# Three RMS norms moved behind the matrix products: the reciprocal root applied by VectorE as sums leave PSUM

## The chip, the cores and the metric

One core of one Trainium2 chip runs the kernel. The metric is the device time of one execution in microseconds (us), lower is better. Engines: PE (TensorE), DVE (VectorE), ACT (ScalarE), POOL (GpSimd); SP only issues DMAs. Each engine works through its own list of instructions in order.

## The reference, cut to what matters

Two layers on 528 tokens (16 meta tokens and 512) of width 1024. Each layer is a mixer with two branches (a diagonal state space "S5" and an RG-LRU) and then a feed-forward part: dense in layer 0, top 2 of 8 experts in layer 1. Every part begins with an RMS norm.

```
def rmsnorm(x, g):
    x32 = x.astype(jnp.float32)
    y = x32 * lax.rsqrt(jnp.mean(x32 * x32, axis=-1, keepdims=True) + EPS)
    return (y * g.astype(jnp.float32)).astype(x.dtype)
...
    for layer in range(DEPTH):
        hn = rmsnorm(hs, mix_norm[layer])
        z = hn @ w_in[layer]
        u_s5 = z[..., :o_x]
        x_lru = z[..., o_x:o_g]
        g_lru = z[..., o_g:o_m]
        gates = jax.nn.sigmoid(z[..., o_m:] + merge_bias[layer]).reshape(...)
        y_a = s5_branch(u_s5, ...) @ s5_w_proj[layer]
        y_b = rglru_branch(x_lru, g_lru, ...) @ lru_w_proj[layer]
        y = gates[:, :, 0, :] * y_a + gates[:, :, 1, :] * y_b
        hs = hs + y @ w_out[layer]
        hn = rmsnorm(hs, ffn_norm[layer])
        if layer % 2 == 0:
            hs = hs + swiglu(hn, dense_w_gate[j], dense_w_up[j], dense_w_down[j])
        else:
            f = moe_swiglu(hn, ...)
            hs = hs + f
    return rmsnorm(hs[:, N_META:], final_norm)
```

The root is one number per token; `g` is one number per channel. So `hn @ W` equals `(x*g) @ W` with each token's column multiplied by its root afterwards.

## The kernel before

**Layout.** Activations lie transposed: 8 tiles of 128 channels (partitions) by 528 tokens (`hs[:, m, :]`). A weight **unit** is 1024 columns, 512 KB: eight 128x128 blocks. SP loads it into one of three buffers `raw`, ACT rounds it to `wh` (`split_hi`), DVE subtracts to get the rest `wl` (`split_lo`), and PE makes three products for each block, `wh*xh`, `wh*xl`, `wl*xh`, where `xh` and `xl` are the activations split in the same way. The split of unit u+2 stands in step u of ACT's and DVE's lists, and ACT's split waits until PE has done unit u-1 (the same buffer). PSUM has two pairs of banks for sums, `acc[:, 0]` and `acc[:, 1]`, used in turn: unit u waits until the sums of unit u-2 were read (`acc_free`). `side` holds the small products.

**A norm.** `norm(i)`, i = 0 (mixer of layer 0), 1 (dense part), 2 (mixer of layer 1), 3 (experts). ACT squares `hs` into `hn`, PE sums the squares over channels (`add_squares`), ACT takes the root (L718), DVE the reciprocal (L1088), PE spreads it over the partitions (`spread_inverse`, L1626). Then for each of the 8 tiles DVE writes `hn = hs * g * root` (L1097), ACT rounds it to `xh` (L724), DVE writes `xl`. PE's first two units after a norm run interleaved, tile by tile, as `xl` comes (`first_units`, L1641).

**A mixer.** 28 steps k, one unit of `w_in` each: k = 0 to 3 are the S5 input (`u`), k = 4 to 11 alternate an LRU input (`x`) and an LRU gate (`g`), k = 12 to 27 are the merge gates. In every step ACT reads the sums out of PSUM and applies the function of the kind: Copy for u and x, Gelu for g, Sigmoid for gates. The S5 branch goes in eight groups b of three steps each (k = 3+3b, 4+3b, 5+3b), called part 0, 1 and 2 here:

- part 0: PE makes `taps` and transposes (L1685, L1689), ACT copies `taps` (L822), PE goes on (L1695); ACT then copies `m1`, `m1y`, and DVE builds `m3`, `m2`, `m2y`. It needs `m1t` of POOL.
- part 1: PE (L1708, L1709), then DVE's chain `rot`, `turned`, `cr`, `sr`.
- part 2: PE (L1716 to L1718), then ACT copies `ys` and issues 8 DMAs (L843).

Part 1 of group 0 also needs `uu`, which goes through device memory: each `u` step writes `u_d`, and at k = 4 ACT issues 8 loads of `uu` (L785). The LRU pairs q = 0 and 1 sit in groups 2 and 4: in part 0 `lru_pair` (ACT: tanh, exp, root; DVE between), in part 1 `lru_scan` and `lru_out` (DVE `ii`, two scans, `gg`, `ybl`; ACT `ybh`), and after them DVE's convolution of that step's `x` tile (`conv`, L1111 and L1113; k = 4, 6, 8, 10). The LRU's gate sigmoids (`gate_sigmoid`, `ra` and `ii`, L756) follow in ACT's list, and part 0 of group b waits on PE for those up to 2b-1.

**Start.** SP issues `cols`, the 8 tiles of x, then three units. ACT squares all eight tiles, then computes exp, sin and cos for the S5 constants; POOL makes the powers 2 to 8 of a complex number of 64 columns one after the other (`product`), then prepares `m1t`. DVE's list holds two blocks of small work in the first mixer, `turns` in step 0 and `softplus` in step 1 (`mixer(0, (turns, softplus))`, each behind that step's `split_lo`).

**Dense part.** 24 units of gate and up, 12 of down, twice. ACT applies Silu to the gate sums from PSUM (L890), DVE multiplies with the up sums from PSUM, ACT and DVE split the result (`fh`, `fl`).

Of the kernel before, what the change touches and what calls it, by code (L numbers as in the profile page):

```python
# [95 lines left out]
def build(nc, xT, W, cols_d, s5p, s5m, wg, rw, rb, fg, out, hs_d, u_d, y_d, xg_d, yg_d):  # L96
    ctx = ExitStack()
    with ctx:
# [77 lines left out]
        dt1 = place("dt1", [P, GB * P], at=f)  # L176

# [11 lines left out]
        ft = place("ft", [P, 2, T], at=f)  # L189
        f = [LR()[0] + 4 * 12 * T, LR()[1]]  # L190
# [111 lines left out]
        x_landed, small_landed = sem("x_landed"), sem("small_landed")  # L302
# [80 lines left out]

        def perm(x):

            return x.rearrange("p j c -> p c j")
# [89 lines left out]
        def _(pool):  # L476
# [23 lines left out]
            pool.wait_ge(prep_act, 4)  # L500
# [5 lines left out]
            def product(outr, outi, ar, ai, br, bi, x1=t1, x2=t2):  # L506

                tt(x1, ar, br, ALU.mult)
                tt(x2, ai, bi, ALU.mult)
                tt(x1, x1, x2, ALU.subtract)  # L510
                tt(x2, ar, bi, ALU.mult)
                tt(outi, ai, br, ALU.mult)
                tt(outi, outi, x2, ALU.add)
                link(g.tensor_copy(outr, x1))


            pool.wait_ge(prep_dve, 2)
# [10 lines left out]
            for k in range(2, L + 1):  # L528
                product(apr[:, k, :], api[:, k, :], apr[:, k - 1, :], api[:, k - 1, :], apr[:, 1, :], api[:, 1, :])
            for l in range(LAYERS):  # L530
# [13 lines left out]
                for r in range(2):  # L544
                    pool.dma_start(gw[:, r, :, :], wg[l, :, r, :, :]).then_inc(wg_landed, 16)  # L545
                for b in range(2):
                    pool.dma_start(pbuf[:, b, :, :], s5m[l, b, :, :, :]).then_inc(pb_landed[b], 16)
# [128 lines left out]
        def _(act):  # L676
# [23 lines left out]
            def square(i, m):  # L700
                if i == 0:
                    act.wait_ge(x_landed, 16 * DK)
                else:
# [7 lines left out]

            def norm(i):
                if i == 0:
                    act.wait_ge(const_ready, 1)
                    sqrt_table()
                act.wait_ge(ss_ready, i + 1)
# [5 lines left out]
                for m in range(DK):  # L722
                    act.wait_ge(hn_ready, i * DK + m + 1)
                    a.activation(xh[:, m, :], hn[:, m, :], ACT.Copy).then_inc(xh_ready, 1)  # L724

            def lru_pair(l, q):
# [3 lines left out]
                act.wait_ge(prep_dve, 4)  # L730
# [46 lines left out]
            def mixer(l):  # L777
                u0, a0 = mix_u[l], mix_acc[l]
                for k in range(U_IN):
                    split_hi(u0 + k + 2)  # L780
# [8 lines left out]
                    arrived(u0 + k)  # L789
                    src = acc[:, k % 2, :, 0:TH]  # L790
                    if kind == "u":
                        if l and m == 0:
                            act.wait_ge(hs_ready, hs_at_norm[2])
                        a.activation(uperm[:, m, :, :].rearrange("p j (b c) -> p b c j", b=2),
                                     src.rearrange("p b (c j) -> p b c j", j=L), ACT.Copy).then_inc(acc_free[k % 2], 1)
                        act.wait_ge(acc_free[k % 2], a0 + k // 2 + 1)
                        act.dma_start(u_d[8 * m:8 * m + 8].rearrange("g h j c -> (g h) (j c)"),
                                      uperm[:, m, :, :].rearrange("p j c -> p (j c)")).then_inc(u_out, 16)
                    elif kind == "x":
                        if m or l:  # L800
                            act.wait_ge(xc_ready, l * MT + m)
                        if m == 0:
                            act.wait_ge(const_ready, 3)
                        a.activation(halves(xpad[:, 3:3 + T]), src, ACT.Copy).then_inc(acc_free[k % 2], 1)

                    elif kind == "g":
                        a.activation(live(l, gg[:, m, :]), summed(l, acc[:, k % 2, :, :]), ACT.Gelu_apprx_tanh)\
                            .then_inc(acc_free[k % 2], 1)
                    else:
                        if m == 0:  # L810
                            act.wait_ge(xl_ready, xl_at_norm(2 * l) + DK)
                            if l:
                                act.wait_ge(hs_saved, 32)
                        a.activation(live(l, gates[:, m, :]), summed(l, acc[:, k % 2, :, :]), ACT.Sigmoid,
                                     bias=col("merge_bias", l, m)).then_inc(acc_free[k % 2], 1)
# [63 lines left out]
                square(2 * l + 1, DK - 1)  # L879

            def expert(l, u0, e, e_all):

                with act.Fori(0, 2 * FT // STEP) as it:
                    more = e * (U_FF // RING) + it * (STEP // RING)
                    for i in range(STEP // 2):
# [3 lines left out]
                        arrived(u, more)  # L889
                        a.activation(halves(gt[:, 0, :]), acc[:, 0, :, 0:TH], ACT.Silu).then_inc(acc_free[0], 1)  # L890
# [4 lines left out]
            def down(u0, e, last):  # L895
# [3 lines left out]
                for j in range(FT):  # L899
                    split_hi(u0 + 2 * FT + j + 2, more)  # L900
                    if last and j and (j - 1) % 3:
                        square(2, down_tile(j - 1))
                if last:
                    act.dma_start(hs_d[:, 0:DK - 1, :], hs[:, 0:DK - 1, :]).then_inc(hs_saved, 16)
                    square(2, DK - 1)

# [1155 lines left out]
```

## Time and profile before

| | |
|---|---|
| median of 3 runs | 1889.87 us (1882.42, 1889.87, 1890.69) |
| the profiled execution's own time | 1883.83 us |
| its span, first to last instruction | 1882.3 us |
| mean granted TensorE clock, as a share of full speed | 0.960 |
| PE busy | 1728.1 us, 92% of the span |
| DVE, ACT, POOL busy | 1006.2 us, 772.4 us, 481.2 us |

PE is the engine that is busy nearly throughout, so the time is what PE does and what it waits for. The other engines' idle time matters only where PE waits for them.

### The profile page before, as it was taken

The page shows a single profiled execution, that of the slowest core. Times are in us where ns is not written, and L with a number is a line of the kernel's source. Part 1 is how long each engine was busy: PE and PEld are TensorE (multiplying, and loading weights), DVE is VectorE, ACT ScalarE, POOL GpSimd, SP SyncE. Part 2 cuts the span into 40 slices and gives each one's busy share as a digit, 9 for nine tenths or more (in the row PEclk, how much of TensorE's full clock was granted, in tenths as well). Part 3 has the DMA queues.
Part 4 walks back from the last instruction along what each step waited for, and adds up shares of the span by engine and source line. Part 5 has one row for each costly group of instructions (what it writes and reads, how often), then busy time and mean ns, then how long its engine had stood idle before and what let it go on. Part 6 is the DMA issues. An engine that isn't in the chain of part 4 may idle for free.

```text
span 1882.3 us, 28818 instructions
## 1 busy us (share of the span) xinstructions
PE 1728.1 (92%) x11060; PEld 1541.1 (82%) x11060; DVE 1006.2 (53%) x1289; ACT 772.4 (41%) x964; POOL 481.2 (26%) x1201
## 2 busy tenths in 40 slices
PE   4699998999999999998898997997999999999993
PEld 3698898998999999998786886775788877877882
DVE  5547544634332233324365644636845866866885
ACT  4234424233222122223242424224744765765772
POOL 5878882002000000004577890001000000000001
PEclk9898999998999999998898999998999999999997
DMA  3521222247233322223512222406965976976994
GB/s 119 108 71 54 64 74 68 80 141 285 90 90 100 90 80 89 88 92 121 102 60 64 64 74 76 139 31 243 397 230 190 355 269 229 354 278 225 356 364 166
DMA packets 100217, 290.27 MB, mean 154 GB/s; under 512 B 28400, under 2 KB 28528, under 8 KB 99968
## 3 DMA queue, kind: packets, MB, share of 16 engines
q1 hardware_dynamic: 66960, 241.37, 37.3%
q0 software_dynamic: 9120, 32.02, 4.7%
q10 hardware_dynamic: 24016, 15.25, 3.9%
q8 instruction: 78, 1.28, 0.3%
q14 instruction: 43, 0.35, 0.1%
HBM read 260.09 MB, written 28.51 MB: 153 GB/s over the span
## 4 chain that ended last, share of the span: by engine, by line
PE 73%; DVE 6%; issue 5%; ACT 5%; POOL 4%; DMA 3%; ACTq 2%; SPq 0%; POOLq 0%; DVEq 0%
PE acc L1597 38%; PE acc L1855 7%; PE acc L1856 7%; PE acc L1857 7%; PE side L1597 2%; PE acc L1853 2%; PE side L1695 2%; PE acc L1854 2%; PE acc L1641 1%; ACTq L843 1%; DMA mraw<-in_W 1%; DMA uu<-u_d 1%; POOL pt L487 1%; ACT wh L693 1%; PE side L1901 1%
## 5 line engine op out<-in xcount | busy, mean ns | idle before, releaser
L1597 PE MATMUL acc<-xh,wh 128*128 128x264 f32 (+1 forms) x1600 | 379.9, 307 | 5.4 <-DVEq L1253 2.2
L1071 DVE TENSOR_TENSOR mwl<-mraw,mwh 128x1024 fp32r<-128x1024 f32 x288 | 337.6, 1220 | 73.0 <-ACT mwh L966 72.1
L1597 PE MATMUL acc<-xl,wh 128*128 128x264 f32 (+1 forms) x1600 | 373.7, 304 | 0.0
L1597 PE MATMUL acc<-xh,wl 128*128 128x264 f32 (+1 forms) x1600 | 372.2, 303 | 0.0
L1071 DVE TENSOR_TENSOR wl<-raw,wh 128x1024 fp32r<-128x1024 f32 x164 | 203.5, 1242 | 299.6 <-ACT wh L693 298.9
L966 ACT ACTIVATE mwh<-mraw 128x1024 fp32r<-128x1024 f32 x288 | 288.2, 1053 | 60.7 <-PE acc L1857 32.9
L1597 PEld LDWEIGHTS acc<-xh,wh 128*128 128x128 f32 x1600 | 260.5, 191 | 25.9 <-issue 11.9
L1597 PEld LDWEIGHTS acc<-xl,wh 128*128 128x128 f32 x1600 | 259.8, 191 | 9.2
L1597 PEld LDWEIGHTS acc<-xh,wl 128*128 128x128 f32 x1600 | 258.7, 191 | 10.2
L693 ACT ACTIVATE wh<-raw 128x1024 fp32r<-128x1024 f32 x164 | 172.2, 1051 | 178.1 <-PE acc L1597 142.5
L1855 PE MATMUL acc<-mwh,xth 128*128 128x512 f32 x432 | 171.3, 396 | 7.9 <-ACT ytok L1032 5.4
L1856 PE MATMUL acc<-mwh,xtl 128*128 128x512 f32 x432 | 168.9, 391 | 0.0
L1857 PE MATMUL acc<-mwl,xth 128*128 128x512 f32 x432 | 168.8, 391 | 0.0
L650 POOL DMA_DIRECT2D yg_d<-ytok x11 | 6.0, 542 | 522.1 <-ACT ytok L1032 518.5
L545 POOL DMA_DIRECT2D gw<-in_wg x4 | 2.2, 566 | 425.5 <-DVE hs L1286 425.2
L1855 PEld LDWEIGHTS acc<-mwh,xth 128*128 128x128 f32 x432 | 81.5, 189 | 27.4 <-issue 10.7
L1857 PEld LDWEIGHTS acc<-mwl,xth 128*128 128x128 f32 x432 | 81.5, 189 | 17.5
L1856 PEld LDWEIGHTS acc<-mwh,xtl 128*128 128x128 f32 x432 | 81.6, 189 | 16.4
L1855 PE MATMUL acc<-mwh,hth 128*128 128x512 f32 x216 | 85.9, 398 | 0.0
L1856 PE MATMUL acc<-mwh,htl 128*128 128x512 f32 x216 | 84.2, 390 | 0.0
L1857 PE MATMUL acc<-mwl,hth 128*128 128x512 f32 x216 | 84.2, 390 | 0.0
L1597 PE MATMUL acc<-fh,wh 128*128 128x264 f32 x384 | 78.8, 286 | 0.0
(384 smaller groups left out, 2911.1 us busy)
## 6 DMA issues: line engine op xcount, KB each, us to landing
mraw<-in_W SPq DMA_DIRECT2D x288, 512.0 KB, 5.5
raw<-in_W SPq DMA_DIRECT2D x164, 512.0 KB, 3.5
xg_d<-zero POOLq DMA_DIRECT2D x15, 512.0 KB, 9.9
yg_d<-ytok POOLq DMA_DIRECT2D x9, 512.0 KB, 3.7
xt<-xg_d POOLq DMA_DIRECT2D x8, 512.0 KB, 8.5
yg_d<-zero POOLq DMA_DIRECT2D x5, 512.0 KB, 20.8
hs<-in_xT SPq DMA_DIRECT2D x8, 264.0 KB, 4.9
u_d<-uperm ACTq DMA_DIRECT2D x8, 264.0 KB, 2.1
```

The costliest lines, as they stand in the source:

```text
L487: link(g.tensor_tensor(out, a, b, op))
L693: a.activation(wh[s][:, :], raw[s][:, :], ACT.Copy).then_inc(hi_ready[s], 1)
L843: act.dma_start(y_d[b * GB:(b + 1) * GB, :, j, :].rearrange("g h c -> h g c"), ys[j * GC:(j + 1) * GC, b % 2, :, :]).then_inc(y_out[b % 2] ...
L966: a.activation(mwh[w][:, :], mraw[j % RAWS][:, :], ACT.Copy).then_inc(wide_hi[w], 1)
L1071: return v.tensor_tensor(out, a, b, op)
L1597: ins = mm(out, w, x[:, t0:t1], start=first and i == 0, stop=last and i == 2)
L1695: ins = mm(out4, ident[:, at:at + P], taps[:, :].rearrange("p (g h) -> p g h", g=GB), start=True, stop=True)
L1853: ins = mm(out[0:HALF], hi[:, 0:HALF], mwl[w][:, cols], start=False, stop=False)
L1854: return ins if first else mm(out, hi, mwh[w][:, cols], start=False, stop=last)
L1855: mm(out, hi, mwh[w][:, cols], start=first, stop=False)
L1856: mm(out, lo, mwh[w][:, cols], start=False, stop=False)
L1857: return mm(out, hi, mwl[w][:, cols], start=False, stop=last)
```

## The change

It reorders the norms 0, 1 and 2, and does four things.

1. `xh` and `xl` are split from `hs * g` without the root: ACT writes `xh` with a scale per partition (`scaled_hi`), DVE `xl` in one instruction (`scaled_lo`). PE's first two units no longer wait for the norm; PE makes the sum of squares and the spreading inside `first_units`. ACT copies the spread root to SBUF once for each norm (`rsb_mix`, `rsb_ff`).
2. DVE takes every sum out of PSUM and multiplies it with that copy (`take` in the mixer). ACT's Gelu, Sigmoid and Silu then work in place in SBUF; its Copy for `u` and `x` is gone. In the dense part DVE has three multiplications for a pair of units where it had one.
3. The start: two units are loaded ahead of x, POOL's first loads of `gw` and `pbuf` move ahead of its computation, ACT does the small functions before it splits x, four squares go to DVE, and POOL makes the powers by doubling (3 rounds of 6 instructions on 64, 128 and 256 columns, where there were 7 rounds of 7 on 64).
4. `turns` and `softplus` stand in steps 1 and 2, each behind `split_lo` and `take` of its step.

Norm 3 and the experts stay as they were.

```
         @block.sync
             sp.dma_start(cols[:, :], cols_d).then_inc(small_landed, 16)
+            for u in range(2):
+                sp.dma_start(raw[u][:, :], W[u, :, :]).then_inc(raw_landed[u], 16)
             for m in range(DK):
-                sp.dma_start(hs[:, m, :], xT[:, m, :]).then_inc(x_landed, 16)
-            for u in range(RING):
-                sp.dma_start(raw[u][:, :], W[u, :, :]).then_inc(raw_landed[u], 16)
+                sp.dma_start(hs[:, m, :], xT[:, m, :]).then_inc(x_landed[m // 4], 16)
+            sp.dma_start(raw[2][:, :], W[2, :, :]).then_inc(raw_landed[2], 16)
...
+            n = 1
+            while n < L:
+                ar, ai = apr[:, 1:n + 1, :], api[:, 1:n + 1, :]
...
+                g.tensor_tensor(z1, ar, br, ALU.mult)
+                g.tensor_tensor(z2, ai, bi, ALU.mult)
+                g.tensor_tensor(z3, ar, bi, ALU.mult)
+                tt(z4, ai, br, ALU.mult)
+                g.tensor_tensor(apr[:, n + 1:2 * n + 1, :], z1, z2, ALU.subtract)
+                tt(api[:, n + 1:2 * n + 1, :], z3, z4, ALU.add)
+                n *= 2
...
         ACT
+            def scaled_hi(i, m):
+                name, layer = NORMS[i]
+                a.activation(xh[:, m, :], hs[:, m, :], ACT.Copy, scale=col(name, layer, m)).then_inc(xh_ready, 1)
             def norm(i):
...
+                elif i == 1:
+                    arrived(U_MIX - 1)
+                    scaled_hi(1, 0)
+                    square(1, DK - 1)
+                    for m in range(1, DK):
+                        scaled_hi(1, m)
                 act.wait_ge(ss_ready, i + 1)
                 w = quarter(i)
                 a.activation(rs[:, 0:w], side[:, 0, 0:w], ACT.Sqrt, scale=1.0 / D, bias=EPS)\
                     .then_inc(rms_ready, 1)
...
-                for m in range(DK):
-                    act.wait_ge(hn_ready, i * DK + m + 1)
-                    a.activation(xh[:, m, :], hn[:, m, :], ACT.Copy).then_inc(xh_ready, 1)
+                if i != 1:
+                    split_hi(mix_u[i // 2] + 2)
+                act.wait_ge(spread_ready, i + 1)
+                w = 2 * quarter(i)
+                a.activation(inverse(i)[:, :].rearrange("p (b c) -> p b c", b=2), side[:, 2:4, 0:w], ACT.Copy)\
+                    .then_inc(rsb_ready, 1)
...
             def mixer(l):
...
-                    arrived(u0 + k)
-                    src = acc[:, k % 2, :, 0:TH]
+                    if kind != "x":
+                        act.wait_ge(acc_free[k % 2], a0 + k // 2 + 1)
...
-                        a.activation(live(l, gg[:, m, :]), summed(l, acc[:, k % 2, :, :]), ACT.Gelu_apprx_tanh)\
-                            .then_inc(acc_free[k % 2], 1)
+                        a.activation(live(l, gg[:, m, :]), live(l, gg[:, m, :]), ACT.Gelu_apprx_tanh)\
+                            .then_inc(scaled_ready, 1)
...
         DVE
+            def scaled_lo(i, m):
+                dve.wait_ge(xh_ready, xh_at_norm(i) + m + 1)
+                name, layer = NORMS[i]
+                v.scalar_tensor_tensor(out=xl[:, m, :], in0=hs[:, m, :], scalar=col(name, layer, m),
+                                       in1=xh[:, m, :].bitcast(F32), op0=ALU.mult, op1=ALU.subtract).then_inc(xl_ready, 1)
...
+            def take(l, k):
+                kind, m = KIND[k]
+                rsb = rsb_mix[:, :]
+                dve.wait_ge(*((unit_done[use(mix_u[l] + k)[0]], use(mix_u[l] + k)[1] + 1)))
+                if k == 0:
+                    dve.wait_ge(rsb_ready, 2 * l + 1)
+                sums = acc[:, k % 2, :, :]
...
+                else:
...
+                    ins = tt(live(l, (gg if kind == "g" else gates)[:, m, :]), summed(l, sums), live(l, rsb), ALU.mult)
+                ins.then_inc(acc_free[k % 2], 1)
...
                 for k in range(U_IN):
                     split_lo(u0 + k + 2)
-                    if k < len(setup):
+                    take(l, k)
+                    if k in setup:
                         setup[k]()
...
-            mixer(0, (turns, softplus))
+            mixer(0, {1: turns, 2: softplus})
...
         PE, in first_units
                         if k == DK - 1:
                             ins.then_inc(unit_done[s], 1)
+                    if k == (3 if norm else 4):
+                        for m in range(DK - 2 if norm else 0, DK):
+                            add_squares(norm, m)
+                    if k == (5 if norm else 6):
+                        spread_inverse(norm)
```

**First place: DVE at the hand-over from step 10 to step 12 of layer 0's mixer.** `ybl` is the end of `lru_out`, `xc` is `conv`, `wl_61` the split of unit 13, `wl_62` that of unit 14, `m_75` the start of part 0 of group 3. Before:

```order
L1071 TENSOR_TENSOR gg<-gg,th 128x528 x2
L1071 TENSOR_TENSOR ybl<-gg,ybh 128x528 x2
L1111 TENSOR_SCALAR xc<-xpad,cols 128x528
L1113 SCALAR_TENSOR_TENSOR xc<-xpad,cols,xc 128x528 x3
L1071 TENSOR_TENSOR wl_61<-raw_55,wh_58 128x1024
L1071 TENSOR_TENSOR wl_62<-raw_56,wh_59 128x1024
L1168 SCALAR_TENSOR_TENSOR m_75<-ident,cols,side 128x128 x4
```

After the change:

```order
L1088 TENSOR_TENSOR gg<-gg,th 128x528 x2
L1088 TENSOR_TENSOR ybl<-gg,ybh 128x528 x2
L1159 TENSOR_SCALAR xc<-xpad,cols 128x528
L1161 SCALAR_TENSOR_TENSOR xc<-xpad,cols,xc 128x528 x3
L1088 TENSOR_TENSOR wl_61<-raw_55,wh_58 128x1024
L1088 TENSOR_TENSOR gg<-acc,rsb_mix 128x528
L1088 TENSOR_TENSOR wl_62<-raw_56,wh_59 128x1024
L1088 TENSOR_TENSOR gates<-acc,rsb_mix 128x528
L1216 SCALAR_TENSOR_TENSOR m_75<-ident,cols,side 128x128 x4
```

The two rows with `acc,rsb_mix` are new: the takes of steps 11 and 12. Each stands behind the split of its step.

**Second place: ACT at the same point.** `wh_58` is the split of unit 13, `gg` the Gelu of step 11, `ra` an LRU gate, `wh_59` the split of unit 14, `gates` the sigmoid of step 12. Before:

```order
L746 ACTIVATE ybh<-gg 128x528 x2
L693 ACTIVATE wh_58<-raw_55 128x1024
L807 ACT_TABLE_LOAD
L807 ACTIVATE gg<-acc 128x528
L838 ACTIVATE ys<-side 128x264
L843 DMA y_d<-ys 16x4x66 x8
L756 ACT_TABLE_LOAD
L756 ACTIVATE ra<-side,cols 128x528
L693 ACTIVATE wh_59<-raw_56 128x1024
L814 ACTIVATE gates<-acc,cols 128x528
L822 ACTIVATE taps<-side 128x64
```

After the change:

```order
L776 ACTIVATE ybh<-gg 128x528 x2
L705 ACTIVATE wh_58<-raw_55 128x1024
L826 ACT_TABLE_LOAD
L826 ACTIVATE gg<-gg 128x528
L853 ACTIVATE ys<-side 128x264
L858 DMA y_d<-ys 16x4x66 x8
L786 ACT_TABLE_LOAD
L786 ACTIVATE ra<-side,cols 128x528
L705 ACTIVATE wh_59<-raw_56 128x1024
L829 ACTIVATE gates<-gates,cols 128x528
L837 ACTIVATE taps<-side 128x64
```

ACT's list is the same but for the source: `gg` and `gates` now read what DVE has written, not PSUM.

**Third place: DVE at the start of layer 0's mixer, after the change.** `uperm` are the takes of steps 1, 2 and 3; `p_ang` is the first row of `turns`, `spt_136` the first of `softplus`. The 50 or so small rows that follow each are left out here.

```order
L1088 TENSOR_TENSOR wl_60<-raw_54,wh_57 128x1024
L1088 TENSOR_TENSOR uperm<-acc,rsb_mix 128x66x8
L1088 TENSOR_TENSOR p_ang<-p_cos 128x64
...
L1088 TENSOR_TENSOR wl_61<-raw_55,wh_58 128x1024
L1088 TENSOR_TENSOR uperm<-acc,rsb_mix 128x66x8
L1405 TENSOR_SCALAR spt_136<-spt_137 128x8
...
L1088 TENSOR_TENSOR wl_62<-raw_56,wh_59 128x1024
L1088 TENSOR_TENSOR uperm<-acc,rsb_mix 128x66x8
L1216 SCALAR_TENSOR_TENSOR m_75<-ident,cols,side 128x128 x4
```

Before, no row of DVE between these small blocks read PSUM; now the sums of steps 2 and 3 leave only behind them.

## Rows read from the trace of the kernel before

**Rows 1.** The page: busy us, share of the span and instructions of each engine.

```profile
PE 1728.1 (92%) x11060; PEld 1541.1 (82%) x11060; DVE 1006.2 (53%) x1289; ACT 772.4 (41%) x964; POOL 481.2 (26%) x1201
```

**Rows 2.** Waits of PE over the whole program: us in total, times, longest.

```profile
PE side L1695 <- ACT taps L822: 6.1, 7, 2.4
```

**Rows 3.** Timeline of PE at the start: the very first product, and the first of unit 2.

```profile
32.36 0.78 PE L1641 MATMUL acc<-xh,wh 128*128 128x264 f32 x2 [2.37 <-DVE xl L1071]
...
47.41 0.51 PE L1597 MATMUL acc<-xh,wh 128*128 128x264 f32 x2 [0.51 <-ACT uperm L794]
```

**Rows 4.** The chain that ended last, 4 to 92 us: start, duration, what.

```profile
4.95 6.82 DMA hs<-in_xT
...
54.29 1.24 DVE wl L1071
...
70.67 3.32 PE side L1695 x16
...
78.19 8.39 DMA uu<-u_d
```

**Rows 5.** Timeline of DVE: first row of `turns`, last row of `softplus`.

```profile
42.37 0.34 DVE L1071 TENSOR_TENSOR p_ang<-p_cos 128x64 f32<-128x64 f32 x1
...
60.20 0.22 DVE L1366 TENSOR_SCALAR sp8n<-spt 128x8 f32<-128x8 f32 x1
```

**Rows 6.** The chain around norms 1 and 2: last unit before it, first units after it.

```profile
425.39 6.06 PE acc L1597 x48
...
439.24 14.25 PE acc L1641 x96
...
862.00 6.06 PE acc L1597 x48
...
875.91 13.65 PE acc L1641 x90
```

**Rows 7.** Durations of forms, by line: ns minimum/median/maximum, first and last start.

```profile
L794 ACT ACTIVATE uperm<-acc x8: 1136/1140/1187, 46.2 to 902.8; 128x528 f32<-128x528 f32 x8
...
L1071 DVE TENSOR_TENSOR ft<-gt,acc x24: 700/704/705, 455.5 to 794.5; 128x528 f32<-128x528 f32 x24
```

**Rows 8.** Timeline, layer 0, steps 11 to 12: ACT, then DVE, then PE.

```profile
165.50 0.61 ACT L807 ACTIVATE gg<-acc 128x528 f32<-128x528 f32 x1
166.42 3.65 ACTq L843 DMA_DIRECT2D y_d<-ys  x8
171.47 0.70 ACT L756 ACTIVATE ra<-side,cols 128x528 f32<-128x528 f32 x1
...
167.84 1.22 DVE L1071 TENSOR_TENSOR wl<-raw,wh 128x1024 fp32r<-128x1024 f32 x1
...
172.32 1.04 PE L1685 MATMUL side<-c,m1t 128*128 128x16 f32 x8 [0.21 <-ACT ra L756]
...
173.88 2.00 PE L1695 MATMUL side<-taps,ident 128*128 128x64 f32 x16
```

**Rows 9.** Timeline, layer 0, steps 17 to 18: DVE, then PE.

```profile
226.25 1.26 DVE L1071 TENSOR_TENSOR wl<-raw,wh 128x1024 fp32r<-128x1024 f32 x1 [0.23 <-ACT wh L693]
...
232.68 3.60 PE L1695 MATMUL side<-taps,ident 128*128 128x64 f32 x16 [2.42 <-ACT taps L822]
```

**Rows 10.** Timeline of PE, layer 1, steps 11 to 12.

```profile
1006.38 1.86 PE L1685 MATMUL side<-c,m1t 128*128 128x16 f32 x8 [6.15 <-ACT ra L756]
...
1008.96 3.51 PE L1695 MATMUL side<-taps,ident 128*128 128x64 f32 x16
```

**Rows 11.** The chain at the end of layer 0's mixer: first unit after `y1l`.

```profile
317.16 8.07 PE acc L1597 x48
```

**Rows 12.** Windows: each engine's busy us, TensorE's granted clock, DMA share, GB/s.

```profile
155.00:168.00 13.00, 10.60 (x48) 9.29 (x49) 12.72 (x17) 4.41 (x6) 12.59 (x19) 0.61 0.15 43
```

**Rows 13.** Timeline of POOL in layer 1 beside DVE's `wl` (986.23 to 987.62) and `rot`.

```profile
986.50 1.26 POOL L580 TENSOR_TENSOR pt<-api,by 128x64 f32<-128x64 f32 x1
987.73 0.28 POOL L579 TENSOR_TENSOR pt<-apr,bx 128x64 f32<-128x64 f32 x1
```

More of the change, by code:

```diff
@@ L176, in build @@
         dt1 = place("dt1", [P, GB * P], at=f)
+        f[0] = start + 4 * 15 * T
+        rsb_mix = place("rsb_mix", [P, T], at=f)
         LR = shared(4 * (14 * T + T + 3 + 8))
@@ L189, in build @@
         ft = place("ft", [P, 2, T], at=f)
+        rsb_ff = place("rsb_ff", [P, T], at=[LR()[0] + 4 * 9 * T, LR()[1]])
         f = [LR()[0] + 4 * 12 * T, LR()[1]]
@@ L504, in _ @@
             tt(api[:, 1, :], pp["mag"][:, :], s, ALU.mult)
[L506 to L517, printed above, removed]
+            pool.wait_ge(prep_dve, 4)
             link(g.tensor_scalar(pp["num"][:, :], apr[:, 1, :], 1.0, 0.0, ALU.subtract, ALU.add))
@@ L888, in expert @@
                         split_hi(u + 2, more)
-                        arrived(u, more)
-                        a.activation(halves(gt[:, 0, :]), acc[:, 0, :, 0:TH], ACT.Silu).then_inc(acc_free[0], 1)
+                        act.wait_ge(acc_free[0], e * ACC_FF + it * (STEP // 2) + (i + ff_acc + 1))
+                        a.activation(gt[:, 0, :], gt[:, 0, :], ACT.Silu).then_inc(fs_ready, 1)
                         split_hi(u + 3, more)
@@ L913, in _ @@
                 act.dma_start(pp[n][:, :], s5p[:, i, :]).then_inc(prep_in, 16)
-            for m in range(DK):
-                square(0, m)
             act.wait_ge(prep_in, 16 * 3)
@@ new lines, in norm @@
+            def norm(i):
+                span, w = slice(span_of(i), T), quarter(i)
+                if i == 0:
+                    for m in range(4):
+                        dve.wait_ge(x_landed[m // 4], 64)
+                        scaled_lo(0, m)
+                        dve.wait_ge(x_landed[1], 64)
+                        tt(hn[:, 4 + m, :], hs[:, 4 + m, :], hs[:, 4 + m, :], ALU.mult).then_inc(sq_ready, 1)
+                    for m in range(4, DK):
+                        scaled_lo(0, m)
+                elif i == 1:
+                    for m in range(DK):
+                        scaled_lo(1, m)
@@ L1261, in expert @@
                         split_lo(u + 2, more)
+                        arrived(u, more)
+                        dve.wait_ge(rsb_ready, 2 * l + 2)
+                        tt(halves(gt[:, 0, :]), acc[:, 0, :, 0:TH], halves(rsb_ff[:, :]), ALU.mult).then_inc(acc_free[0], 1)
                         split_lo(u + 3, more)
@@ L1276, in down @@
                     u = u0 + 2 * FT + j
-                    if not (last and j >= FT - 2):
-                        split_lo(u + 2, more)
+                    split_lo(u + 2, more)
                     if j % 3 == 0:
@@ L1289, in down @@
                     v.nop().then_inc(acc_free[m % 2], 1)
+                    if last:
+                        scaled_lo(2, m)
             v.memset(sgn[0:GS, 0:1], -1.0)
@@ L1628, in spread_inverse, with first_units @@
                 ins.then_inc(spread_ready, 1)
-            def first_units(u, split):
+            def first_units(u, split, norm):
                 slots = [use(u + a) for a in range(2)]
```

158 lines of the change are left out of this document (75 added, 83 removed).

## The prediction

> **What bounds the kernel now.** I read the page first: PE is busy 1728.1 us of 1882.3, DVE 1006.2 and ACT 772.4 [rows 1]. So about 150 us are PE's waits and gaps, and only a change in these, or in the rate of PE, can move the time. PE's matrix work stays the same. The list of PE's waits shows 6.1 us in seven waits for `taps` behind ACT [rows 2]. The timeline of PE's gaps gives the places: the start, with no product before 32.36 [rows 3]; then about 2 us for a `wl` that stands behind `turns`, 6 us before `taps` of group 0 and the 8.39 us of the load of `uu` [rows 4]; 7.8 us at norm 1 and 7.9 at norm 2, between the end of one unit and the first product of the next [rows 6]; and the hand-overs of the LRU groups, where a part 0 waits for `ra` or for `taps` [rows 8 to 10]. The dense part and the experts have few gaps, and nothing of the experts changes.
>
> **Start: -11.** The first product no longer waits for the squares, root, spreading and normalised tile. What it still needs is weights, x and a first split. x has landed at 4.95+6.82 = 11.8 [rows 4]; an `xh`, an `xl` (0.65 and 0.71) and what is left of the first weight split (wl 1.2) behind it make about 14.4. The two first units were 14.25 us long at norm 1, at half clock for a part [rows 6]; with the spreading (1.1), the last squares (3.4) and the throttled clock I make it 19, so they end at 33.4. Now the third unit begins at 47.4, 0.5 of it a wait [rows 3], so 46.9 for 33.4: -13.5. Then comes a new queue on DVE. The sums of steps 1, 2 and 3 leave only through `take`, and in DVE's list `turns` stands between takes 1 and 2, `softplus` between 2 and 3. `turns` lasts from 42.37 to 54.2, that is 11.8; `softplus` from 55.5 to 60.4, that is 4.9 [rows 4, 5]. Take 3, and with it the last `u_d` and ACT's copy of `taps` behind it, comes 26.8 after T=33.4, at 60.2. PE has two units of work (12.2) and the clock's loss up to there, so it waits about 12 us in part 0 of group 0. The end of `taps` (70.67+3.32 = 74.0 [rows 4]) becomes about 63, which leaves -11. The load of `uu` still comes 12.5 behind it, since its issue stands at the same place of ACT's list. The powers by doubling (8.1 us of POOL for 24) bring nothing more: with them `m1t` is ready at about 37, with the old ones at about 53, both before 60. Range -8 to -15.
>
> **Norms 1 and 2: -6.1 and -8.0.** At norm 1 `xh` is in use until the last unit ends at 431.45 [rows 6], so one hi (0.65) and one lo (0.75) stand ahead of the first product: 433.1. 96 products (12.2), squares (0.9) and spreading (1.1) end at 447.4 and not 453.5: -6.1. At norm 2 nothing stands ahead: 868.06 + 14.2 = 882.3 for 890.3, where the first units end now (875.91 + 13.65, and some records that are missing at the end) [rows 6]: -8.0. Sum of the gains: -25.1.
>
> **The price of a take.** A DVE instruction with one input from PSUM over 128x528 takes 704 ns; the strided Copy of `uperm` takes 1.14 on ACT [rows 7], and Gelu from PSUM 0.61 [rows 8]. So a take is 0.70, and 1.14 for `uperm`. In the Trainium skill, "VectorE: DVE Perf Modes", Specifications says that VectorE sits closer to SBUF and ScalarE closer to PSUM, which speaks against moving these reads; the rows bear out 0.1 us an instruction. Both engines have the time, so their sum costs nothing. What costs is order: the sums go DVE split, DVE take, ACT function, where ACT once read them at will.
>
> **Hand-over, steps 9 to 12 of layer 0: +8.2.** The LRU chain keeps DVE busy up to the split of unit 13, which ends at 167.84+1.22 = 169.06 [rows 8]. Takes 9 and 10 push this by 1.4, take 11 ends at 171.2. Only then can Gelu start; it ran at 165.50. Behind Gelu in ACT's list are `ys`, the eight issues of `y_d` (3.65), a table load and `ra`; in all 5.97 from Gelu's start to `ra`'s, which gives `ra` at 177.2 to 178.0 for 171.47, and part 0 starts at 178.15, where PE now starts at 172.32 with a wait of 0.21 [rows 8]. So nothing of the delay is covered. Behind `ra` come hi, lo (180.35), take 12 (181.0), `gates` (181.75) and only then `taps`: the last step of part 0 starts at 182.1, now 173.88 [rows 8]. +8.2.
>
> **Steps 15 to 18 of layer 0: +5.8.** The split of unit 19 ends at 226.25+1.26 = 227.5 [rows 9], 1.4 later behind two takes: 228.9. Take 229.55, `gates` 230.3, `ys` and eight issues 234.3, hi 235.4, lo 236.7, take 237.4, `gates` 238.15, `taps` 238.25: the row that starts at 232.68 with a wait of 2.42 [rows 9] starts at 238.45.
>
> **Layer 1: +5.9 and +5.8.** The same two places. In the first PE waits already 6.15 for `ra`; the same counting takes the start of `taps`' products from 1008.96 [rows 10] to 1014.9. The second goes from 1070.9 to 1076.6.
>
> **Other part 0s and ends of the mixers: +7.8.** In groups 6 and 7 of both layers `taps` stands behind a take, which stands behind a late split. A take and the step from engine to engine are 1.3, four times: 5.2. At the end of each mixer the last `gates` precede ACT's Gelu of `yt`, and the next unit starts only behind that at 317.16 [rows 11]: 1.3 twice, 2.6. Group 1, 3 and 5 have no LRU chain and slack. In the dense part a pair of units leaves about 7 us between the last split and the next need, so two takes more cost nothing; without that cover they would cost 0.7 for each of 24 units, 17 us.
>
> **Clock: +4.** After a stretch with waits TensorE runs at the lower of its two levels: 155 to 168 has a granted clock of 0.61 [rows 12], which over 13 us is 5.1 us of lost rate at the most. New waits of 6 and 8 us bring at least one more such stretch; the gaps that vanish at the norms may take one away. I put +4, between 0 and twice 5.1.
>
> **POOL: 0.** POOL prepares layer 1's groups nearly without a pause. One of its operations takes 1.26 us beside DVE's `wl`, which reads two tiles in SBUF, and 0.28 beside `rot`, which reads PSUM and one of SBUF [rows 13]. A take is of the second kind. The Trainium skill ("SBUF — State Buffer", Who interferes with whom) says so too: a DVE instruction with one SBUF input does not contend with GpSimd, one with two contends with its reads. If takes did block POOL, 9 takes of 0.7 up to group 7 would add +6.
>
> **Sum.** -11 -6.1 -8.0 = -25.1; +8.2 +5.8 +5.9 +5.8 +7.8 = +33.5; clock +4: +12.4. The profiled execution took 1883.8, so 1896.2; the median shown stands 6.0 above that one, but one of its three runs stands 1.4 below. I add half: **1899 us**.
>
> **Rivals.**
> - *The hand-overs cost little* (0.25). DVE's LRU chain and the takes may pack better than I count: if a hand-over costs 1.9 and not 5.8 to 8.2, the gains win: -25.1 + 4x1.9 + 4 = -13.5, about 1873. For this speaks that the shift of takes 9 and 10 would vanish if DVE's LRU chain, which waits for ACT and PE at several places, had idle time to give; against it, that DVE has none from 155 to 168 (12.72 of 13 us busy [rows 12]) and that PE waits 0.21 to 6.15 there already, so that no slack is left [rows 8 to 10]. It is decided at 3 us a hand-over and no clock term.
> - *Slower still* (0.20). Each of the four new waits is followed by its own stretch at the low clock: four times 4 to 5, less the one counted, +12 to +16; or takes block POOL in layer 1 (+6). 1911.
> - *The start gives nothing* (0.10). If the tile loads are as slow behind two units as x alone was and DVE is late from step 1 on, take 3 lands where it does now: +11, 1910. It needs 26.8 to become 38.
> - *The change doesn't do what it says*: the root is not the last wait at the norms. At norm 2 hs is written tile by tile to the end, so the first tiles could be split earlier and the rest wait for hs: the norm then gives -4. That is 4 us of the range and no case by itself.
>
> **Chances.** My forecast 0.45, the three others 0.25, 0.20, 0.10. Within 0.5% of 1889.87 (9.4 us, about what a measurement can tell) are 1880.4 to 1899.3: over half of the forecast's case (0.26) and a little of the first rival and of the last (0.04), so 0.30; faster is the rest of the first rival, 0.22; slower 0.48. The likeliest case's own range is 1888 to 1908; with the rivals 1868 to 1913.
>
> **What would show it.** After the change: first product near 14.4, and PE's longest early wait in part 0 of group 0, released by ACT's `taps` behind DVE's take; PE goes over norms 1 and 2 with gaps below 2 us; PE's waits for `ra` and `taps` in the LRU groups grow to 6 to 12 us each, ACT idle before Gelu or `gates` with DVE's take as releaser; no wait of PE in the dense part; POOL's groups as long as before. Wrong would be: gaps at the hand-overs under 3 us; dense units waiting for `acc`; or the norm's gap still there. It fails most easily in the size of the hand-overs, counted from one execution with the order of the new lists.

## The result and the profile after

The changed kernel takes 1911.87 us (median of 4 runs, 1911.02 to 1915.59) for 1889.07 before: ratio 1.0124, 95% interval 1.0097 to 1.0152. The forecast of 1899 was slower too, but 13 us short: the range to 1913, which takes in the rivals, just holds the result, the forecast case's own range of 1888 to 1908 does not. Two executions, one of e8 (3172 us) and one of e12 (4783 us), fell far outside all others and stand in no median here. The profiled execution took 1911.0 with a span of 1909.5, for 1882.3 before: +27.2 us between the two that are compared below, where the forecast's sum had +12.4.

The page of the changed kernel: busy us, share and instructions of each engine.

```profile
PE 1732.4 (91%) x11060; PEld 1546.5 (81%) x11060; DVE 1065.2 (56%) x1373; ACT 759.7 (40%) x946; POOL 449.5 (24%) x1170
```

PE has the same 11060 products and 4 us more busy time. DVE has 59 us more work than in [rows 1], but that is over 1900 us and says little. The waits of PE tell more (us in total, times, longest):

```profile
PE side L1745 <- ACT taps L837: 38.2, 14, 12.7
PE side L1735 <- ACT ra L786: 17.7, 3, 9.4
```

The waits for `taps` were 6.1 us in seven waits [rows 2] and are 38.2 in fourteen. The start, in the timeline of PE:

```profile
15.29 0.78 PE L1686 MATMUL acc<-xh,wh 128*128 128x264 f32 x2 [15.29 <-DVE xl L1105]
...
58.75 1.54 PE L1745 MATMUL side<-taps,ident 128*128 128x64 f32 x6 [12.72 <-ACT taps L837]
```

and in that of DVE, with the takes of steps 1, 2 and 3 (`uperm`), the first row of `turns`, the split behind it, and the last row of `softplus`:

```profile
35.43 1.13 DVE L1088 TENSOR_TENSOR uperm<-acc,rsb_mix 128x528 f32<-128x528 f32 x1
36.40 0.21 DVE L1088 TENSOR_TENSOR p_ang<-p_cos 128x64 f32<-128x64 f32 x1
...
48.33 1.45 DVE L1088 TENSOR_TENSOR wl<-raw,wh 128x1024 fp32r<-128x1024 f32 x1
49.71 1.09 DVE L1088 TENSOR_TENSOR uperm<-acc,rsb_mix 128x528 f32<-128x528 f32 x1
...
55.67 0.24 DVE L1416 TENSOR_SCALAR sp8n<-spt 128x8 f32<-128x8 f32 x1
...
56.96 1.10 DVE L1088 TENSOR_TENSOR uperm<-acc,rsb_mix 128x528 f32<-128x528 f32 x1
```

The first product comes 17 us earlier than in [rows 3]. Take 3 ends at 58.1, `taps` is copied at once, and PE has waited 12.72 us for it. The hand-over of steps 11 to 12 of layer 0 (ACT, DVE, PE; compare [rows 8]):

```profile
159.31 0.64 ACT L826 ACTIVATE gg<-gg 128x528 f32<-128x528 f32 x1 [3.19 <-DVE gg L1088]
160.26 3.71 ACTq L858 DMA_DIRECT2D y_d<-ys  x8
165.38 0.70 ACT L786 ACTIVATE ra<-side,cols 128x528 f32<-128x528 f32 x1
168.93 0.73 ACT L829 ACTIVATE gates<-gates,cols 128x528 f32<-128x528 f32 x1 [1.91 <-DVE gates L1088]
...
157.43 1.23 DVE L1088 TENSOR_TENSOR wl<-raw,wh 128x1024 fp32r<-128x1024 f32 x1
158.58 0.69 DVE L1088 TENSOR_TENSOR gg<-acc,rsb_mix 128x528 f32<-128x528 f32 x1
...
166.22 1.86 PE L1735 MATMUL side<-c,m1t 128*128 128x16 f32 x8 [7.63 <-ACT ra L786]
...
169.83 3.68 PE L1745 MATMUL side<-taps,ident 128*128 128x64 f32 x16 [0.81 <-ACT taps L837]
```

Read it from the bottom: PE waits 7.63 us for `ra`; `ra` stands behind the eight issues and `ys`; these behind Gelu; Gelu, idle for 3.19 us, waits for DVE's take, and the take for the split in front of it. Every link of the forecast's chain is there. What it did not weigh enough is the last row: 16 transposes that took 2.00 us in [rows 8] take 3.68, at half clock (granted 0.50 from 169.8 to 173.5).

Where the 27 us come from, as the shift of one product against the same product of before (start in the trace after, minus start in the trace before):

| stretch | shift at its end | this stretch | forecast |
|---|---|---|---|
| start, to `taps` of group 0 | -11.7 | -11.7 | -11 |
| layer 0, to part 1 of group 3 | -0.9 | +10.8 | +8.2 |
| to part 1 of group 5 | +5.5 | +6.4 | +5.8 |
| groups 6 and 7, to part 1 of group 7 | +14.9 | +9.4 | +2.6 |
| end of the mixer | +16.2 | +1.3 | +1.3 |
| norm 1, first two units | +9.0 | -7.2 | -6.1 |
| dense part | +11.3 | +2.3 | 0 |
| norm 2 | +3.6 | -7.7 | -8.0 |
| layer 1, to group 11 (its group 3) | +9.2 | +5.6 | +5.9 |
| to group 13 | +19.6 | +10.4 | +5.8 |
| groups 14 and 15 | +25.9 | +6.2 | +2.6 |
| end of the mixer, norm 3, experts | +27.2 | +1.3 | +1.3 |

Gains 26.6 (forecast 25.1), losses 53.8 (forecast 33.5 and 4 for the clock, which is inside the rows here). Both mixers together lose 48.8 us ahead of their ends. Windows over the two mixers, from the end of group 0's part 1 to just before the first product on `y1h`, split the loss in two (50 us with the ends; us, then busy times, then the granted clock, DMA share, GB/s). After the change:

```profile
79.00:333.00 254.00, 223.26 (x1669) 213.65 (x1668) 135.22 (x201) 83.52 (x119) 161.48 (x433) 0.89 0.21 59
929.00:1177.00 248.00, 211.80 (x1184) 179.34 (x1183) 132.88 (x198) 83.34 (x119) 159.80 (x433) 0.90 0.21 60
```

Before:

```profile
90.00:317.00 227.00, 211.87 (x1670) 203.78 (x1669) 121.27 (x179) 84.32 (x122) 171.21 (x435) 0.95 0.23 66
925.00:1150.00 225.00, 207.77 (x1185) 176.33 (x1183) 119.35 (x175) 83.75 (x121) 169.36 (x433) 0.93 0.23 67
```

Window less PE's busy time is PE's idle time: it grows from 15.1 to 30.7 us in layer 0 and from 17.2 to 36.2 in layer 1, 34.6 together. The other 15.4 us (11.4 and 4.0) are the same products taking longer, at a granted clock of 0.89 and 0.90 for 0.95 and 0.93.

### The profile page after: what moved, and what is told of

Its sections match the earlier page's. It is cut to its first block, busy times and chain, and to the rows that moved or that the text cites. A ratio compares the mean times of both kernels' runs of the same rounds, so it can differ in the third digit from the quotient of the medians.

```text
span 1909.5 us, 28874 instructions
## 1 busy us (share of the span) xinstructions
PE 1732.4 (91%) x11060; PEld 1546.5 (81%) x11060; DVE 1065.2 (56%) x1373; ACT 759.7 (40%) x946; POOL 449.5 (24%) x1170
## 3 DMA queue, kind: packets, MB, share of 16 engines
q8 instruction: 78, 1.28, 0.3%
## 4 chain that ended last, share of the span: by engine, by line
PE 74%; DVE 8%; issue 5%; ACT 5%; ACTq 4%; DMA 3%; POOL 0%; POOLq 0%; DVEq 0%; SPq 0%
PE acc L1647 38%; PE acc L1900 7%; PE acc L1902 7%; PE acc L1901 7%; ACTq L858 3%; PE side L1647 2%; PE side L1745 2%; PE acc L1686 2%; PE acc L1898 2%; PE acc L1899 1%; DVE wl L1088 1%; ACT wh L705 1%; DMA uu<-u_d 1%; DMA mraw<-in_W 1%; PE side L1946 1%
## 5 line engine op out<-in xcount | busy, mean ns | idle before, releaser
L1647 PE MATMUL acc<-xh,wh 128*128 128x264 f32 (+1 forms) x1600 | 384.7, 311 | 5.6 <-DVEq L1300 2.4
L1647 PE MATMUL acc<-xl,wh 128*128 128x264 f32 (+1 forms) x1600 | 377.8, 307 | 0.0
L1647 PE MATMUL acc<-xh,wl 128*128 128x264 f32 (+1 forms) x1600 | 376.1, 305 | 0.0
L1647 PEld LDWEIGHTS acc<-xh,wh 128*128 128x128 f32 x1600 | 264.6, 194 | 26.7 <-issue 10.3
L1647 PEld LDWEIGHTS acc<-xh,wl 128*128 128x128 f32 x1600 | 262.3, 193 | 10.6
L1900 PEld LDWEIGHTS acc<-mwh,xth 128*128 128x128 f32 x432 | 81.5, 189 | 27.6 <-issue 10.8
L1745 PE MATMUL side<-taps,ident 128*128 128x64 f32 x256 | 44.4, 346 | 38.2 <-ACT taps L837 38.2
```

Of the source, the lines that this page charges most:

```text
L1647: ins = mm(out, w, x[:, t0:t1], start=first and i == 0, stop=last and i == 2)
L1745: ins = mm(out4, ident[:, at:at + P], taps[:, :].rearrange("p (g h) -> p g h", g=GB), start=True, stop=True)
L1900: mm(out, hi, mwh[w][:, cols], start=first, stop=False)
```

## The experiments

Two theories. **O (order):** the time is lost because ACT's list stands still at a function that waits for DVE (split, then take), and PE needs what stands behind it. **L (load):** it is lost because DVE has a take more in each step. All kernels but e9 start from the changed one. Ratios are to the kernel before, beside which 1.0124 is that of the change. Each set of runs had its own runs of the kernel before (medians 1887.7 for e1 to e4, 1891.2 for e5 to e8, 1888.6 for e9 to e12, beside 1889.07 for the changed kernel), so differences in us to the changed kernel can be off by 3 or so.

| run | us | ratio to before, 95% |
|---|---|---|
| e1 function last | 1874.95 | 0.9930 (0.9899 to 0.9962) |
| e2 taps first | 1880.41 | 0.9956 (0.9937 to 0.9975) |
| e3 take first | 1888.28 | 1.0003 (0.9982 to 1.0024) |
| e4 turns in pieces | 1902.02 | 1.0080 (1.0057 to 1.0103) |
| e5 old powers | 1911.20 | 1.0103 (1.0072 to 1.0134) |
| e6 dense takes twice | 1912.09 | 1.0107 (1.0076 to 1.0137) |
| e7 orders together | 1857.62 | 0.9836 (0.9794 to 0.9877) |
| e8 e7 and take first | 1865.00 | 0.9872 (0.9829 to 0.9914) |
| e9 before, ACT and convolution reordered | 1880.82 | 0.9963 (0.9947 to 0.9980) |
| e10 convolution late | 1907.53 | 1.0103 (1.0065 to 1.0142) |
| e11 function last, once | 1872.98 | 0.9924 (0.9900 to 0.9947) |
| e12 e7 and rotation ahead of take | 1864.63 | 0.9881 (0.9837 to 0.9924) |

**e1 and e11, the function last.** `function()` is the Gelu or Sigmoid of step k; from step 4 on it stood ahead of the branches of parts 0, 1 and 2, and stands behind them now (the issue of `u_d`, in steps 0 to 3, stays where it was):

```
                         if b < MT:
                             gate_sigmoid(l, 2 * b)
+                    if k >= 4 and k < U_IN - 1:
+                        function()
...
                 s5_out(l, (MT - 1,))
+                function()
```

> In ACT's list the Gelu or Sigmoid of a step stands behind the step's S5 work (taps, m1, ys and the eight issues, the LRU gate) from step 4 on, and the last sigmoid behind s5_out. All else as after the change. Theory O (order: what is lost is ACT's list standing still at a function that waits for DVE's split and take): the hand-over of steps 9 to 12, now +10.6 in layer 0, falls to about +3, that of steps 15 to 18 from +5.9 to 0 to 1, groups 6 and 7 from +4.7 and +4.3 to under 1 each, the same in layer 1; 30 us in all, about 1882. Rival L (load: DVE is fuller by 0.7 us a step and the low clock multiplies it): DVE's list is the same, so the result stays at 1903 to 1912.

> As e1, with the last sigmoid applied once instead of twice; the count of finished functions on which DVE's merge waits is then the right one. One ACT instruction of 0.7 us less, not on PE's path: within 3 us of e1, 1872 to 1878.

e1 (its last sigmoid is applied twice) came out at 1874.95 and e11 at 1872.98, 37 and 39 us under the changed kernel, with DVE's list as it was. Theory L, by which the result had to stay above 1903, is out. In e11 layer 0's loss behind group 3 is gone: the shift at part 1 of groups 5, 6 and 7 is -0.2, -0.4 and -0.5 (after the change +5.5, +10.6, +14.9). It isn't free: at part 1 of group 1 it loses 5.5 us against the changed kernel. Gelu behind the LRU gate costs ACT a second change of table (1.28 us) ahead of `taps`, PE waits 1.40 us for `taps`, and its clock is at half from 98.1 to 108.3 us.

**e2, taps first.** Only the small copy moves:

```
                         a.activation(taps[:, :], ...).then_inc(taps_ready, 1)
+                        if k >= 4:
+                            function()
```

> Only ACT's copy of taps stands ahead of the step's function in the part 0 steps. Theory O: this frees the waits for taps (groups 3, 5, 6, 7 of both layers, 1.5 to 5 us each), not those for ra: 15 to 18 us, about 1895. Rival L: no change, 1908 to 1912.

1880.41: 31 us, twice what theory O had promised. Steps 17 and 18 of layer 0 in e2, DVE, ACT, PE:

```profile
235.22 1.29 DVE L1093 TENSOR_TENSOR wl<-raw,wh 128x1024 fp32r<-128x1024 f32 x1 [6.18 <-ACT wh L705]
...
235.09 0.20 ACT L840 ACTIVATE taps<-side 128x64 f32<-128x64 f32 x1
237.16 0.73 ACT L830 ACTIVATE gates<-gates,cols 128x528 f32<-128x528 f32 x1 [1.86 <-DVE gates L1093]
...
235.35 3.68 PE L1750 MATMUL side<-taps,ident 128*128 128x64 f32 x16 [3.39 <-ACT taps L840]
```

`taps` now leaves before the split and take that it stood behind; the same products started at 238.28 after the change, with a wait of 5.20. The four waits for `taps` that are left are 19.1 us, 12.7 of them at group 0, for 38.2 in fourteen; those for `ra` are 9.6 for 17.7, those for `sr` 11.0 for 7.6. That is 24 us of waits less, and 31 of time. Most of the rest is PE's rate behind a wait: in windows over the two mixers its products take 430.0 us for 435.1. Group 6 of layer 0 shows it best. After the change, in the timeline of PE:

```profile
269.53 3.67 PE L1745 MATMUL side<-taps,ident 128*128 128x64 f32 x16 [2.79 <-ACT taps L837]
272.96 0.79 PE L1647 MATMUL acc<-xh,wh 128*128 128x264 f32 x2
...
274.43 0.64 PE L1647 MATMUL acc<-xh,wh 128*128 128x264 f32 x2
275.75 0.41 PE L1647 MATMUL acc<-xh,wh 128*128 128x264 f32 x2
```

A wait of 2.79 us for 0.55, then 3.67 for 2.00 and a unit of 7.2 for about 6 us: between the parts 1 of groups 5 and 6 the shift grows by 5.1.

**e3, the take ahead of the split.**

```
+                    if k == 0:
+                        split_lo(u0 + 2)
                     take(l, k)
+                    if k:
+                        split_lo(u0 + k + 2)
```

> DVE takes the sums of a step before it splits the weights of two steps on (from step 1). Theory O: every serial chain split, take, function is shorter by one split (1.2 us) at eight or so places, 8 to 12 us, about 1901, unless the split then comes too late for the next unit. Rival L: the load is the same, 1908 to 1914.

1888.28, 24 us faster than the change, twice the forecast, again without a microsecond less work on DVE. Theory O names the lever (the chain in front of ACT's function) and undersizes it. The waits for `taps` are 21.2 us for 38.2, those for `ra` 8.5 for 17.7. The run also has a loss of its own in layer 1: PE waits 3.08 us for `sr` at 952 (group 9, its group 1), where the changed kernel doesn't wait, and 3.08 at 988, where it waits 1.42. DVE and POOL at the first of the two, in e3:

```profile
946.51 4.20 DVE L1088 TENSOR_TENSOR cr<-turned,cosT 128x260 f32<-128x260 f32 x1
950.63 1.48 DVE L1088 TENSOR_TENSOR sr<-turned,sinT 128x260 f32<-128x260 f32 x1
...
946.37 0.31 POOL L591 TENSOR_TENSOR pt<-apr,bx 128x64 f32<-128x64 f32 x1
...
950.13 0.28 POOL L592 TENSOR_TENSOR pt<-api,by 128x64 f32<-128x64 f32 x1
```

`cr` takes 0.43 us in every group of the changed kernel; here it takes 4.20, beside 16 back-to-back operations of POOL, and ends 0.3 us behind the last of them. With the slow stretch behind the wait this costs 8.1 us up to group 10. So it is no split that comes late. The second wait of 3.08 wasn't traced to a cause.

**e4, `turns` in pieces.**

```
-            mixer(0, {1: turns, 2: softplus})
+            mixer(0, {0: lambda: turns(0), 1: lambda: turns(1), 2: lambda: turns(2),
+                      3: lambda: turns(3), 5: softplus})
```

> turns is cut into four pieces of about 3 us behind takes 0 to 3, softplus moved to step 5. Theory (the 12.7 us wait of PE in part 0 of group 0 is the queue behind turns and softplus): the wait falls under 2 us, the last product of taps from 62 to about 50, and the load of uu starts earlier by as much; part 1 of group 0 is then bound by uu or by POOL's table at about 64 for 75.5. 9 to 12 us, about 1901. Rival: POOL's tables, which follow turns, keep part 1 where it is, and nothing is won after it: 1908 to 1912.

1902.02, 10 us. In PE's timeline of e4:

```profile
49.30 3.67 PE L1745 MATMUL side<-taps,ident 128*128 128x64 f32 x16 [3.00 <-ACT taps L837]
65.56 0.67 PE L1758 MATMUL side<-uu,m 128*128 128x66 f32 x2 [4.49 <-DMA uu<-u_d]
```

The wait is 3.00 for 12.72 (under 2 was expected), and the product behind the load of `uu` follows 10 us earlier (75.50 after the change). The interval touches that of the changed kernel, but the trace shows the 10 us at group 0: the queue behind `turns` and `softplus` was the wait.

**e5, the old powers.** POOL's loop over `product` as before the change.

> The kernel after the change with POOL's powers again one after the other (7 rounds of 7 instructions). Theory (doubling brings nothing here): m1t is ready near 57 for 42.8, PE's first step of part 0 waits for it, but taps' products waited to 58.8 for DVE's take anyway: 0 to +2 us, 1912 to 1914. Rival (POOL's chain is on the path): all of the 14 us come back, 1926.

1911.20, no change. POOL and PE in e5:

```profile
52.70 1.28 POOL L592 TENSOR_TENSOR m1t<-pt,pt 128x512 f32<-128x512 f32 x1
...
54.08 1.86 PE L1732 MATMUL side<-c,m1t 128*128 128x16 f32 x8 [8.54 <-issue]
...
59.94 2.39 PE L1742 MATMUL side<-taps,ident 128*128 128x64 f32 x10 [3.07 <-ACT taps L834]
```

One wait of 12.7 us becomes two of 8.54 (which ends as `m1t` does) and 3.07, and the end of `taps`' products moves by 1.2. In e4 or e7, where `taps` is ready at 49, `m1t` at 54 would have been the wait; that pairing wasn't run.

**e6, the dense part's takes twice.**

```
+                        tt(halves(gt[:, 1, :]), acc[:, 0, :, 0:TH], halves(rsb_ff[:, :]), ALU.mult)
                         tt(halves(gt[:, 0, :]), acc[:, 0, :, 0:TH], ...).then_inc(acc_free[0], 1)
```

> The kernel after the change, but in the dense part DVE does each of the two multiplications with the root twice, the first into a tile that nobody reads: 48 more instructions of 0.70 us, 33.8 us of DVE's work. Theory (the dense part has some 7 us of cover a pair): 0 to +1 us, 1912. Rival L (DVE's load is what costs): +0.7 to +1.4 us for each of 24 pairs, 17 to 34 us, 1929 or more.

1912.09, no change. The windows of the dense part, e6, then the changed kernel:

```profile
480.00:780.00 300.00, 300.00 (x2454) 300.00 (x2453) 147.74 (x177) 75.61 (x92) 0.00 (x0) 1.00 0.30 95
```

```profile
480.00:780.00 300.00, 300.00 (x2454) 300.00 (x2453) 123.74 (x137) 74.92 (x90) 0.00 (x0) 1.00 0.30 94
```

24 us more of DVE's work in 300 us, and PE makes the same 2454 products in each: where the order leaves room, more load cost nothing.

**e7 and e8, the orders together.** ACT: taps first in steps 4 to 11, the function last in steps 12 to 26. DVE: the convolution of step 10 behind take 11, `turns` in pieces; in e8 the take first as well.

> Three orders together: taps ahead of the function in steps 4 to 11, the function behind the step's S5 work in steps 12 to 26, DVE's convolution of step 10 behind take 11, turns in four pieces and softplus in step 5. Theory O: the gains of the single ones add up except where they free the same wait: 31 us from the lists of ACT, 9 to 10 from turns, 3 to 4 from the convolution in front of Gelu of step 11: 1866 to 1870. Rival: DVE's LRU chain and the uu load take the place of the freed waits, 1876 to 1880.

> The same as e7 and DVE takes the sums ahead of its weight split. Theory O: with ACT no longer in front of PE the order of take and split hardly matters, within 4 us of e7 either way: the split comes later where a unit waits for wl, the take earlier where one waits for acc.

e7: 1857.62, 54 us under the changed kernel and 1.6% under the kernel before (interval 1.2 to 2.1%). It does every take of the change. PE's waits in e7:

```profile
PE side L1776 <- DVE sr L1096: 15.5, 4, 4.6
PE side L1768 <- DMA uu<-u_d: 12.1, 2, 6.9
...
PE side L1755 <- ACT taps L841: 6.2, 4, 3.7
...
PE side L1745 <- ACT ra L786: 5.0, 3, 2.5
```

38.2 and 17.7 us for `taps` and `ra` have become 6.2 and 5.0. What is left in their place are DVE's `sr` in the LRU groups and the load of `uu`, but they cost less than the rival of e7 had it, and e7 lies 8 us under even theory O's range. e8 is 1865.00, 7 us above e7 where at most 4 either way was expected, but its interval overlaps e7's: take first shows no gain once ACT is out of the way. In its trace it falls back by 8.1 us between groups 9 and 10, at the same place as e3 and in the same way (`cr` takes 4.19 us beside POOL's 16 operations, PE waits 3.07 for `sr`); ahead of this place in layer 1 it is level with e7 to 0.4 us.

**e9, the kernel before with e7's orders of ACT and of the convolution.** `turns` stays in one piece.

> The kernel before the change with the orders of e7 that it can have: taps ahead of the function in steps 4 to 11, the function behind the S5 work in steps 12 to 26, the convolution of step 10 behind the split of step 11. The function still reads PSUM. Theory (the orders give back what the takes cost, and little else): its own waits for taps are 6.1 us, so 2 to 6 us faster than before, 1884 to 1888; a later function frees acc later and may cost some of it. Rival (the orders are what makes e7 fast, with or without the change of the norms): near e7, 1865 or less.

1880.82, 8 us under before, more than was expected and far from e7. The waits of PE in e9:

```profile
PE acc L1607 <- ACT gates L815: 11.9, 4, 4.4
```

The kernel before has no such wait. Where ACT's function itself empties PSUM, a late function holds `acc` and PE's next unit. With the takes DVE has freed `acc` long before. So the change and the order belong together: these orders alone gain 8 us, the change alone loses 23, both together gain 31 to 34. Some 10 of these may be the pieces of `turns` (e4), which e9 doesn't have; whether they would gain as much in the kernel before wasn't run.

**e10, the convolution late.**

```
+                    if k == 11:
+                        conv(l, 3)
...
-                    if kind == "x":
+                    if kind == "x" and m < 3:
                         conv(l, m)
```

> The kernel after the change, but DVE's convolution of step 10 stands behind take 11. Theory O: Gelu of step 11, the eight issues and ra start 2 to 3 us earlier in both layers, and with less half-clock time behind the shorter wait it is 6 to 9 us: 1903 to 1906. Rival L: no DVE work is saved, 1911.

1907.53, but its interval holds the changed kernel's ratio. The waits for `ra` at the two hand-overs fall from 7.63 and 9.43 us to 5.1 and 6.8, as theory O had it. From `taps`' products of group 2 to part 1 of group 3 of layer 0 the loss is 8.8 for 9.9 us, and the same stretch of layer 1 loses 1.3 for 4.2: right in sign, smaller than said. In this execution another 3.4 us go at group 1 of layer 0, where a wait of 0.99 us is followed by half clock and the changed kernel's of 0.65 is not.

**e12, the rotation ahead of the take.**

```
                     split_lo(u0 + k + 2)
+                    if k in (10, 16):
+                        rotate(l * NB + (k - 4) // 3)
                     take(l, k)
```

> e7 with DVE's rotation ahead of take 10 and take 16, the two LRU steps where PE still waits 3.4 to 4.6 us for sr. Theory: the rotation starts as soon as PE's products are there and not behind a take that waits for the whole unit; if PE's products of part 1 come only behind the unit, the order gives at most the take's 0.7 us: 0 to -3 us of each wait with the clock behind it, 1850 to 1857. Rival: the take is late then and its function too, 1858 to 1862.

1864.63, above both the theory's and the rival's number, and inconclusive: the interval overlaps e7's. In its trace PE waits 2.61 us for `sr` at group 2 of layer 0 where e7 waits 3.38, and 3.98 for `ra` at group 3 where e7 waits 2.50. The wait was handed on.

## Why the forecast was right, and where it fell short

**Direction and mechanism: right.** "The sums go DVE split, DVE take, ACT function, where ACT once read them at will" is what e1, e2, e3 and e11 show, each by moving one thing in a list and no work.

**The start: right** (-11.7 for -11), its parts too: first product 15.29 for 14.4, the wait of 12.72 for "about 12", `taps`' products ending at 62.4 for 63. `m1t` was ready at 42.8 and not 37, but nothing hung on it. e4 shows that the wait is the queue behind `turns` and `softplus`, e5 that the doubling brings nothing.

**Norms 1 and 2: right** (-7.2 for -6.1, -7.7 for -8.0). "The dense part: 0" missed 2.3: the first take of the dense part stands behind a weight split, and that one behind ACT's copy of the root and a change of table, so PE waits 2.12 us at 464.6. The other 23 pairs cost nothing, even doubled (e6).

**The four long hand-overs: right as waits.** `taps`' products came later by 7.4, 5.9, 5.7 and 6.6 us, for the 8.2, 5.8, 5.9 and 5.8 said: 25.5 for 25.7 in all.

**"Other part 0s and ends of the mixers: +7.8": right as waits too.** The ends are 1.3 and 0.8 for 1.3 each. In groups 6 and 7 of both layers `taps`' products came 6.4 us later for 5.2; the longest wait is 2.79 at group 6 of layer 0, where the eight issues took 5.35 us and not 3.65 and pushed the split. But by the shift of their parts 1 the four groups cost 5.1, 4.3, 4.0 and 2.3.

**"Clock: +4": the step that failed.** I counted one more stretch at the lower level, since there were two long waits. From the start of `taps`' products to part 1 of the same group, where PE hardly waits, the traces show the loss behind each wait. Behind the four hand-overs it is 3.2, -0.1, -0.1 and 3.9 us: the second of layer 0 and the first of layer 1 had their slow stretch already before [rows 9, 10]. In groups 6 and 7 of both layers it is 2.8, 3.1, 1.6 and 1.6, behind waits of 1.0 to 2.8 us. That is 16 us over both mixers, and 15.4 by the windows, for 4. So layer 1's second hand-over makes +10.4 of +5.8: 6.6 of wait and 3.9 of clock.

The rival "slower still" named this mechanism, with 12 to 16 us more of it and 1911, and was given 0.20. Its number is the measured one, in part by luck: two of its four hand-overs have no new slow stretch, and the groups with short waits, which it doesn't name, make up for them. That the forecast's range held is owed to this rival.

**POOL: right.** Its groups in layer 1 are prepared with 122.7 us of busy time in 980 to 1160 for 130.5 before, and PE waits nowhere there for `m1t`.

## What to carry to other kernels

When work moves from engine A to engine B, look not at B's load but at A's list: what used to be an operation that A could do at once becomes a wait, and everything behind it in A's list waits too. Put such an operation behind what other engines need (here the order of ACT's and DVE's lists is worth 54 us of 1912). An early take by one engine frees the buffer, and that is what allows the other's function to come late. Price each new wait of the matrix engine as the wait and the slow stretch after it.

## What was not expected of the hardware

A wait of 2.79 us of PE at group 6 of layer 0 (0.55 before) costs about 5 us: the 16 transposes behind it take 3.67 us for 2.00 at a granted clock of 0.50, and the unit runs at half pace from 272.96 to about 275.7, before the rate returns. Over the mixers the granted clock fell from 0.95 and 0.93 to 0.89 and 0.90 with PE's work unchanged. That PE falls to the lower of two levels (1.2 for 2.4 GHz) after idle time is also what the Trainium skill says ("TensorE: Matmul & The Clock Gate", Part 1: The HAM clock gate); the trace agrees in kind, 3.67 us for 2.00 being nearly the factor of two.

A wait as short as 0.99 us (e10, group 1 of layer 0) was followed by half clock for 6.8 us; waits of 1.24 us (before, at 219) and 1.42 us (after, at 996) were not followed by any.

Eight DMA issues on ACT's queue take 3.65 to 3.9 us in most groups, but 4.4 to 5.35 in four of 16 before the change and in three after; the longest, at group 6 of layer 0, made the split behind it late.

DVE's `cr` (128x260, two tiles of SBUF in) takes 0.43 us, but 4.2 us at three places: group 9 of e3 and groups 1 and 9 of e8. Each time it began 0.14 us behind the first of 16 back-to-back operations of POOL and ended 0.3 us behind the last. Elsewhere `cr` ran into such a series too and took 0.43, as at group 9 of the changed kernel, where it began 0.37 us behind the first. Why it is held in the one case and not in the other is not shown.
